# A two-layer hybrid decoder trunk on eight cores: a planner that assumes later DMA landings

## The chip, the cores and the metric

The kernel runs as one program on the 8 cores of one Trainium2 chip. Each core takes one prompt sequence and 16 sample sequences; nothing passes between the cores. The metric is device microseconds of the slowest core for one execution.

## The reference, cut to what matters

```python
# per layer (2 layers), for a prompt (2048 tokens) and 16 samples (8 tokens each) per core
h = modulate(rmsnorm(x, norm_ffn1), sh1, sc1)          # sh, sc, g from silu(c) @ w_ada + b_ada
x = x + 0.5 * g1 * swiglu(h, ffn1_w_gu, ffn1_w_down)   # 1024 -> 2 x 2816 -> 1024
h = modulate(rmsnorm(x, norm_mix), sh2, sc2)
z, xbc, dt_raw, sc_b, sc_c, sc_h, gate_ssd, gate_sc = split(h @ w_in)
xbc_c = silu(causal_dwconv(xbc) + ssd_conv_b)          # state-space branch
y, s_new = ssd_scan(x_heads, dt, a, B, C, s_ssm)       # chunks of 128, carried state
y_ssd = group_rmsnorm((y + d * xh) * silu(z)) @ w_out_ssd
y_sc = (sc_b * causal_dwconv(sc_c * sc_h)) @ w_out_sc  # short-convolution branch
x = x + g2 * ((sigmoid(gate_ssd) * y_ssd + sigmoid(gate_sc) * y_sc) @ w_o)
h = modulate(rmsnorm(x, norm_ffn2), sh3, sc3)
x = x + 0.5 * g3 * swiglu(h, ffn2_w_gu, ffn2_w_down)
# outputs: rmsnorm(x), the new ssm states, the last rows of both convolutions
```

## The kernel before, in words

The activations are held transposed, channels on the partitions. A core's 2176 tokens are five tiles: four prompt tiles of 512 tokens (k = 0 to 3) and one sample tile of 128 tokens (`SMP`). Each layer is an FFN on tiles 2, 3, SMP, an FFN on tiles 0, 1, then the mixing part (`mix_layer`) tile by tile, then a second FFN on the same two groups of tiles. In the FFNs, weights of a gate block and an up block (256 columns each, fp32 in HBM, cast to bf16 by the DMA) are loaded by `wblk` on GpSimd's queue, the down weights by `wload`. The weights of the mixing part are used once per tile, so they are first copied to bf16 in a scratch tensor `wscr` in HBM (`conv_one`, from HBM to HBM on GpSimd's queue, spread over the FFNs and, in layer 0, over the first tile of the mixing part), and then loaded from there by `wmix` on SyncE's queue.

All weight blocks but the down ones share five slots `ws`, in rotation. A load into a slot waits until TensorE has made its last read of the block that was there. The blocks of `w_ada` (72 in all, `mod_block`) go through the same slots, on GpSimd's queue; four of them stand in each of the output projections (phase D) of tiles 0 and 1 of layer 0.

A tile of the mixing part has phase B (projection of xbc and z, 24 groups of 8 matmuls in the 512-token tile, results in PSUM banks 0 to 7 in rotation), phase C (short-convolution branch, 40 groups) and phase D (gates, output projections, 24 groups). Beside phases C and D runs the chunked scan (`chunk_steps`), with its decay rows broadcast from HBM into three buffers `Rb`. Beside the end of phase D of tiles 0, 1, 2 run the 16 sample sequences (`seq_steps`: 6, 5 and 5 of them). A sequence loads its state into one of two buffers `s0A`, adds to it (8 VectorE instructions), stores it (`ssm_s_out`), and its buffer is loaded again for the sequence after next. Loads and stores of it are all on GpSimd's queue. The steps use PSUM banks 4, 6 and 7.

The order of the work on each engine is planned by the program before anything runs. `Prog.op` records every instruction (a group of matmuls is one unit) with its dependencies. `Prog.schedule` makes six passes; each is a `forward` pass, a list schedule which takes for the engine that is free first, among the units whose inputs are there (by the planner's own clock), the one with the earliest `key`; between passes `backward` sets the keys as the latest start of each unit by the same costs. The order with the shortest planned end is the one that `emit` writes into the five in-order instruction streams, with semaphore waits. The planned times themselves are written nowhere: on the chip an instruction runs as soon as its semaphores allow and what stands ahead of it on its engine is done. A DMA is planned so:

```python
if u.dma is not None:                       # forward
    srv = max(t + d + PRE[e], srv) + u.cost
    u.end = srv + POST[e]
...
if u.dma is not None:                       # backward
    srv = max(t + POST[e], srv) + u.cost
    free[e] = max(free[e], t) + u.dur
    rend[u] = srv + PRE[e] + u.dur
```

Here `d` is the issue (`ISSUE`, 0.55 us on GpSimd's queue, 0.1 on SyncE's), `PRE` is 1.6 and 1.5 us, and `cost` is the transfer, fp32 bytes by 337 GB/s (half of that for loads of `wscr`, one and a half times for the copies), one after the other for all queues. `end` is the time from which a unit that depends on the DMA is ready.

Of the kernel before, what the change touches and what calls it, by code (L numbers as in the profile page):

```python
# [85 lines left out]
OVER = {"dve": 0.084, "act": 0.098, "pool": 0.04, "pe": 0.0, "sp": 0.0}  # L86
ISSUE = {"pool": 0.55, "sp": 0.1}
PRE = {"pool": 1.6, "sp": 1.5}
POST = {"pool": 1.6, "sp": 1.1}

LOOK = {"pe": 0.1, "act": 0.1, "dve": 0.1, "pool": 0.1, "sp": 0.0}
TABPEN = 1.0
# [4 lines left out]
class Prog:  # L97
# [89 lines left out]
    def forward(self):  # L187
# [13 lines left out]
        while left:  # L201
# [32 lines left out]
            if u.dma is not None:  # L234
                srv = max(t + d + PRE[e], srv) + u.cost
                u.end = srv + POST[e]
            else:
# [21 lines left out]
    def backward(self, T):  # L259
# [11 lines left out]
        while left:  # L271
# [19 lines left out]
            if u.dma is not None:  # L291
                srv = max(t + POST[e], srv) + u.cost
                free[e] = max(free[e], t) + u.dur
# [1733 lines left out]
```

How the kernel before makes its waits and increments, by code:

```python
    def replay(self, eng, e):  # L329
        for it in self.q[eng]:
            if it[0] == "w":
                e.wait_ge(it[1].h, it[2])
            else:
                ins = it[1](e)
                if it[2] is not None:
                    ins.then_inc(it[2].h, it[3])
```

## Time and profile before

| | |
|---|---|
| median of 2 runs | 3830.16 us (3829.73 to 3830.59) |
| profiled execution, its own time | 3826.63 us |
| span of its slowest core (core 7) | 3825.1 us |
| spans of the 8 cores | 3796.8 to 3825.1 us |
| TensorE busy | 3599.1 us (94%) |
| VectorE, ScalarE, GpSimd busy | 47%, 43%, 21% |

All rows are of core 7, the slowest. Times of windows count from the start of its span. The layers follow in time: first FFN of layer 0 to about 600 us, its mixing part to about 1500, second FFN of layer 0 and first of layer 1 to about 2500, mixing part of layer 1 to about 3350, last FFN to the end. The idle time of TensorE is the window less its busy time.

### The profile page before, as it was taken

The page shows a single profiled execution, that of the slowest core. Times are in us where ns is not written, and L with a number is a line of the kernel's source. Part 1 is how long each engine was busy: PE and PEld are TensorE (multiplying, and loading weights), DVE is VectorE, ACT ScalarE, POOL GpSimd, SP SyncE. Part 2 cuts the span into 40 slices and gives each one's busy share as a digit, 9 for nine tenths or more (in the row PEclk, how much of TensorE's full clock was granted, in tenths as well). Part 3 has the DMA queues.
Part 4 walks back from the last instruction along what each step waited for, and adds up shares of the span by engine and source line. Part 5 has one row for each costly group of instructions (what it writes and reads, how often), then busy time and mean ns, then how long its engine had stood idle before and what let it go on. Part 6 is the DMA issues. An engine that isn't in the chain of part 4 may idle for free.

```text
span 3825.1 us, 66619 instructions; the slowest of 8 cores (3796.8 to 3825.1 us)
## 1 busy us (share of the span) xinstructions
PE 3599.1 (94%) x22436; PEld 1816.7 (47%) x22436; DVE 1797.1 (47%) x3583; ACT 1631.4 (43%) x2765; POOL 787.7 (21%) x1044
## 2 busy tenths in 40 slices
PE   5999998699899899999999999989999999999998
PEld 2544445344444455554445544454444445555443
DVE  3322127558576754333323222376776777432322
ACT  4320128546465655313303211296555657532231
POOL 1111102423333321111111111034241514100000
PEclk9999999899999999999999999999999999999999
DMA  8899673885756435796886656346656553535353
GB/s 185 113 146 176 113 133 113 176 233 174 201 196 193 137 106 134 115 158 114 136 138 113 114 137 122 77 138 182 214 170 215 174 165 122 137 69 96 66 109 82
DMA packets 136349, 544.46 MB, mean 142 GB/s; under 512 B 16000, under 2 KB 19616, under 8 KB 132464
## 3 DMA queue, kind: packets, MB, share of 16 engines
q0 software_dynamic: 76384, 335.54, 45.9%
q1 hardware_dynamic: 59632, 204.66, 16.7%
q8 instruction: 188, 3.08, 0.3%
q14 instruction: 145, 1.19, 0.1%
HBM read 725.98 MB, written 91.05 MB: 214 GB/s over the span
## 4 chain that ended last, share of the span: by engine, by line
PE 70%; DMA 11%; issue 8%; DVE 5%; ACT 4%; POOL 1%; DVEq 0%; ACTq 0%; POOLq 0%; SPq 0%
PE psum L490 70%; DMA ws<-wscr 2%; DMA ws<-w_ada 2%; DMA ssm_s_out<-s0A 2%; DMA ws<-ffn_w_gu 1%; DVE yg L483 1%; DMA wdq<-ffn_w_down 1%; DMA x<-xT_in 1%; DMA s0A<-s0A_in 1%; ACT L467 1%; DVE n_tmp L483 1%; ACT yg L467 0%; ACT E L467 0%; ACT P L467 0%; ACT Q L467 0%
## 5 line engine op out<-in xcount | busy, mean ns | idle before, releaser
L490 PE MATMUL psum<-P,ws 128*128 128x512 bf16 x5120 | 1160.6, 383 | 57.4 <-DMA ws<-wscr 31.7
L490 PE MATMUL psum<-Q,ws 128*128 128x512 bf16 x5120 | 1151.6, 382 | 27.9 <-DMA ws<-wscr 5.2
L490 PEld LDWEIGHTS psum<-P,ws 128*128 128x128 bf16 x5120 | 493.5, 99 | 641.4 <-issue 93.8
L490 PEld LDWEIGHTS psum<-Q,ws 128*128 128x128 bf16 x5120 | 492.0, 98 | 609.5 <-issue 56.2
L490 PE MATMUL psum<-hid,wdq 128*128 128x512 bf16 (+1 forms) x3520 | 662.5, 348 | 5.5 <-DMA wdq<-ffn_w_down 5.5
L474 DVE TENSOR_TENSOR hid<-f_sg,psum 128x512 bf16<-128x512 f32 (+1 forms) x440 | 266.9, 607 | 826.1 <-PE psum L490 787.1
L467 ACT ACTIVATE f_sg<-psum 128x512 f32<-128x512 f32 (+1 forms) x440 | 233.5, 531 | 871.0 <-PE psum L490 852.5
L490 PEld LDWEIGHTS psum<-hid,wdq 128*128 128x128 bf16 x3520 | 313.7, 98 | 334.7 <-issue 11.1
L483 DVE SCALAR_TENSOR_TENSOR x<-psum,modT,x 128x512 f32<-128x512 f32 x192 | 143.8, 750 | 481.1 <-PE psum L490 480.8
L483 DVE SCALAR_TENSOR_TENSOR yg<-psum,xbcv,yg 128x510 f32<-128x510 f32 (+2 forms) x384 | 268.3, 741 | 138.6 <-ACT hist_x L471 132.7
L467 ACT ACT_TABLE_LOAD x209 | 268.1, 1283 | 119.3 <-PE psum L490 98.1
L486 POOL DMA_DIRECT2D ws<-ffn_w_gu x176 | 94.3, 536 | 862.3 <-PE psum L490 859.0
L474 POOL TENSOR_TENSOR E<-tok,Rb 128x512 f32<-128x512 f32 x128 | 132.3, 1040 | 307.0 <-DVE tok L1424 224.2
L467 ACT ACTIVATE n_sq<-x 128x512 bf16<-128x512 f32 x120 | 73.1, 627 | 219.4 <-PE psum L490 114.6
L467 ACT ACTIVATE E<-E 128x1024 f32<-128x1024 f32 (+2 forms) x166 | 159.5, 966 | 14.5 <-POOL E L474 12.0
L474 DVE TENSOR_TENSOR n_tmp<-x,n_rstd 128x512 f32<-128x512 f32 x192 | 137.2, 733 | 50.0 <-ACT n_rstd L467 29.4
L467 ACT ACTIVATE n_tmp<-x 128x512 f32<-128x512 f32 x84 | 51.9, 627 | 220.2 <-DVE x L483 168.0
L486 POOL DMA_DIRECT2D ws<-w_ada x72 | 38.9, 541 | 479.8 <-PE psum L490 471.1
L467 ACT ACTIVATE p_sg<-psum 128x512 f32<-128x512 f32 (+1 forms) x160 | 83.8, 531 | 123.8 <-PE psum L490 101.9
L490 PE MATMUL psum<-m,ws 128*128 128x512 bf16 x512 | 118.9, 385 | 4.2 <-POOL m L474 3.9
L486 POOL DMA_DIRECT2D wdq<-ffn_w_down x64 | 34.4, 539 | 414.0 <-PE psum L490 412.8
L490 PE MATMUL psum<-vT,ws 128*128 128x512 bf16 x512 | 117.7, 379 | 1.1 <-DMA ws<-wscr 1.1
(229 smaller groups left out, 3662.3 us busy)
## 6 DMA issues: line engine op xcount, KB each, us to landing
ws<-wscr SPq DMA_DIRECT2D x352, 512.0 KB, 4.5
ws<-ffn_w_gu POOLq DMA_DIRECT2D x176, 512.0 KB, 8.2
wdq<-ffn_w_down POOLq DMA_DIRECT2D x64, 704.0 KB, 12.8
ws<-w_ada POOLq DMA_DIRECT2D x72, 512.0 KB, 11.3
wscr<-w_in POOLq DMA_DIRECT2D x64, 512.0 KB, 15.0
Rb<-ascr POOLq DMA_DIRECT2D x64, 512.0 KB, 5.9
xscr<-x POOLq DMA_DIRECT2D x8, 2048.0 KB, 10.2
s0A<-s0A_in POOLq DMA_DIRECT2D x32, 512.0 KB, 8.2
```

The costliest lines, as they stand in the source:

```text
L467: P.op("act", lambda e: e.activation(out=out, in_=in_, func=func, **kw), reads=reads, writes=writes, tab=TABF.get(func), dur=0.17 + 0.85e- ...
L474: P.op(eng, lambda e: e.tensor_tensor(out=out, in0=a, in1=b, op=op), reads=reads, writes=writes, n=fsz(out))
L483: P.op("dve", lambda e: e.scalar_tensor_tensor(out=out, in0=a, scalar=s, in1=b, op0=op0, op1=op1, **kw), reads=reads, writes=writes, dur=0 ...
L486: P.op(eng, lambda e: e.dma_start(out=out, in_=in_), reads=reads, writes=writes, dma_sem=sem, cost=max(nel(out), nel(in_)) * 4 * scale / 3 ...
L490: P.op("pe", lambda e: e.matmul(out, lhsT=lhsT, rhs=rhs, start=start, stop=stop), reads=reads, writes=writes, inc=inc, n=k * max(fsz(rhs), ...
```

## The change

One line of constants of the planner is changed: the time from the end of a DMA's transfer until whoever waits for it is ready. It goes from 1.6 to 7.0 us for DMAs of GpSimd's queue and from 1.1 to 5.0 us for those of SyncE's. It is used in `forward` and in `backward`, for every DMA. No instruction is added, removed or altered; what can differ is the order on each engine.

```diff
 ISSUE = {"pool": 0.55, "sp": 0.1}
 PRE = {"pool": 1.6, "sp": 1.5}
-POST = {"pool": 1.6, "sp": 1.1}
+POST = {"pool": 7.0, "sp": 5.0}
```

## Rows read from the trace of the kernel before

**Rows 1.** The page, part 1: busy time by engine.

```profile
PE 3599.1 (94%) x22436; PEld 1816.7 (47%) x22436; DVE 1797.1 (47%) x3583; ACT 1631.4 (43%) x2765; POOL 787.7 (21%) x1044
```

**Rows 2.** Windows: PE, PEld, DVE, ACT, POOL busy, granted clock, DMA share, GB/s.

```profile
0.00:120.00 120.00, 75.09 (x524) 37.91 (x525) 43.49 (x108) 44.05 (x69) 16.39 (x30) 1.00 0.85 167
120.00:600.00 480.00, 466.73 (x2735) 228.98 (x2734) 135.70 (x279) 117.58 (x213) 58.31 (x113) 0.99 0.84 137
600.00:1500.00 900.00, 808.30 (x5404) 420.43 (x5402) 594.00 (x1194) 540.95 (x919) 290.27 (x326) 0.95 0.60 169
1500.00:2500.00 1000.00, 991.05 (x5971) 490.96 (x5969) 293.65 (x596) 251.37 (x430) 111.17 (x213) 1.00 0.70 123
2500.00:3350.00 850.00, 799.90 (x5350) 417.05 (x5349) 591.52 (x1181) 546.92 (x931) 281.21 (x309) 0.97 0.55 168
```

**Rows 3.** Waits of PE, whole span: us in total, times, longest.

```profile
PE psum L490 <- DMA ws<-wscr: 38.0, 10, 17.0
PE psum L490 <- DMA ws<-w_ada: 26.0, 12, 8.6
...
PE psum L490 <- DVE s0A L483: 6.2, 6, 1.5
```

**Rows 4.** Waits of PE, window 600 to 1500.

```profile
PE psum L490 <- DMA ws<-wscr: 32.8, 7, 17.0
PE psum L490 <- DMA ws<-w_ada: 12.3, 3, 8.6
```

**Rows 5.** The page, part 6: DMA issues, count, KB each, median us to landing.

```profile
ws<-wscr SPq DMA_DIRECT2D x352, 512.0 KB, 4.5
ws<-ffn_w_gu POOLq DMA_DIRECT2D x176, 512.0 KB, 8.2
wdq<-ffn_w_down POOLq DMA_DIRECT2D x64, 704.0 KB, 12.8
ws<-w_ada POOLq DMA_DIRECT2D x72, 512.0 KB, 11.3
wscr<-w_in POOLq DMA_DIRECT2D x64, 512.0 KB, 15.0
...
s0A<-s0A_in POOLq DMA_DIRECT2D x32, 512.0 KB, 8.2
ssm_s_out<-s0A POOLq DMA_DIRECT2D x32, 512.0 KB, 6.9
```

**Rows 6.** GpSimd's timeline in the FFN of tiles 0 and 1.

```profile
2340.15 0.55 POOL L486 DMA_DIRECT2D ws<-ffn_w_gu  x1 [10.95 <-PE psum L490]
...
2353.97 0.53 POOL L486 DMA_DIRECT2D ws<-ffn_w_gu  x1 [11.62 <-PE psum L490]
```

**Rows 7.** TensorE's timeline in the mixing part of layer 0.

```profile
688.20 1.90 PE L490 MATMUL psum<-P,ws 128*128 128x512 bf16 x8
...
744.42 3.57 PE L490 MATMUL psum<-P,ws 128*128 128x512 bf16 x8 [17.01 <-DMA ws<-wscr]
```

**Rows 8.** The chain that ended last, at the same place: start us, us.

```profile
696.35 47.82 DMA ws<-wscr
```

**Rows 9.** Waits of PE, window 700 to 760.

```profile
PE psum L490 <- DMA ws<-wscr: 26.0, 5, 17.0
```

**Rows 10.** The chain that ended last, window 985 to 1050.

```profile
1010.92 11.35 DMA ssm_s_out<-s0A
...
1022.98 0.74 POOL s0A L486
...
1024.80 14.90 DMA ws<-w_ada
```

**Rows 11.** TensorE's timeline at the landing of that load.

```profile
1039.94 0.58 PE L490 MATMUL psum<-scT,ws 128*128 128x17 bf16 x16 [8.58 <-DMA ws<-w_ada]
```

**Rows 12.** The tile s0A: its adds, ns min/median/max.

```profile
L483 DVE SCALAR_TENSOR_TENSOR s0A<-s0A,cdA,psum x256: 333/342/349, 767.9 to 3083.8; 128x128 f32<-128x128 f32 x128
```

**Rows 13.** All DMAs into the slots ws.

```profile
DMA to landing us min/median/max: 3.1/6.2/47.8
```

## The prediction

> **What bounds the kernel now.** I read the shares of busy time first, then windows by stage, then TensorE's waits, and last the timelines at its longest waits. TensorE is busy for 3599.1 us of a span of 3825.1 [rows 1], and every other engine for less than half of it. So the time can only move by what happens to TensorE's idle time, 226 us, and the question is where it lies and who ended it. The windows [rows 2] give it by stage (window less busy): start to 120 us 44.9; rest of the first FFN 13.3; mixing part of layer 0 91.7; the FFNs between the layers 9.0; mixing part of layer 1 50.1; the rest, 17, is in the last FFN and its tail. The FFNs are full. What an order can win or lose lies in the two mixing parts, 142 us, and in the start.
>
> Of the idle time, waits that ended with a weight landing are 38.0 us for the loads of wscr and 26.0 for w_ada [rows 3], 64 us together. Of these the mixing part of layer 0 has 32.8 + 12.3 = 45 us [rows 4]. The other 47 us of idle time there, and nearly all of the 50 in layer 1 (where 38.0 - 32.8 = 5 us at most are for wscr), are many short waits for VectorE, ScalarE and GpSimd, and gaps without a releaser.
>
> **What the change does, step by step.** It adds no instruction and no wait, so its direct cost is zero; the planner believes every landing 5.4 us (GpSimd's queue) or 3.9 us (SyncE's) later. The belief before and after, as issue + PRE + transfer + POST, against the measured medians [rows 5]: a gate or up block 0.55 + 1.6 + 3.1 + 1.6 = 6.9, now 12.3, measured 8.2; a w_ada block the same, measured 11.3; a down block 8.0, now 13.4, measured 12.8; a copy into wscr 8.4, now 13.8, measured 15.0; a state load 5.3, now 10.7, measured 8.2; a state store the same, measured 6.9; a load of wscr 4.2, now 8.1, measured 4.5. So the new belief is nearer for three kinds (w_ada, down, copies), the old one for the others, most clearly for the 352 loads of wscr. The new plan is not simply a truer one.
>
> *Step 1, the weight loads in the FFNs.* A load is issued when its slot comes free. Gate loads follow each other every 13.8 us [rows 6], the time of one pair of blocks, and with five slots a block is loaded about one pair ahead. 12.3 us still fits in 13.8, so without w_ada blocks nothing in the plan moves; with a w_ada block and a copy in every pair the planner will see queueing and small gaps. But there is little else that TensorE could do there, and order cannot delay the groups much. I put this at 0, bounds -5 to +10 (of 22 us idle in the two windows from 120 to 600 and 1500 to 2500).
>
> *Step 2, the loads of wscr in the mixing parts.* A group of 8 matmuls takes TensorE 1.90 us [rows 7], less where they run on in each other, and a block has two or more groups, so four other slots give about 14 us from the freeing of a slot to its next use. 8.1 us fits as 4.2 did. SyncE's queue holds hardly anything else, and slots are taken in rotation, so its order can't change much. The great wait here is one load that took 47.8 us from issue to landing [rows 8], while late copies, decay rows and the loads shared the DMA engines; TensorE stood for 17.0 us and its next 8 matmuls took 3.57 us in place of 1.90 [rows 7]. The copies are tied to TensorE's progress and GpSimd's queue takes them when they are ready, in either plan; so I leave this wait as it is: 0, with bounds of -26 (all five waits for wscr between 700 and 760 us gone [rows 9]) and +17 (one more such).
>
> *Step 3, GpSimd's queue.* Here the change should be seen. GpSimd issues in order, and whatever stands behind an issue that waits for a landing waits too. At 1022.98 us it issued a state load that had to wait for the store of the same buffer, 11.35 us from issue to landing where the old plan believed 5.3; behind it stood a w_ada load, issued at 1024.80 and landed 14.9 us later [rows 10]. TensorE waited 8.6 us for it [rows 11]; a group behind such a wait took 1.7 us longer in the other place [rows 7]. With a store of 10.7 us in the plan, the state load is ready later and the w_ada load would go ahead of it; also its own latest start is 5.4 us earlier. I take 8.6 us and 1.7 us of slow matmuls off, and about 4 of the remaining 26.0 - 8.6 = 17 us of waits for w_ada: -14 us. Bounds: 0, if the plan leaves them in the same place, and -26, all waits for w_ada.
>
> *Step 4, all that is reordered without need.* Where a landing is really earlier than planned, TensorE, VectorE and ScalarE have been given work in an order for a later time. On TensorE the pieces of the scan and of the sequences are put before groups that wait for weights, and then the weights are there and the pieces' inputs (VectorE, ScalarE) are not. No row shows what this costs; the idle time of the mixing parts that is not for DMAs, 142 - 45 - 5 = 92 us, is its nearest measure. What stands behind such a wait is everything on TensorE. I take a sixth more, +15 us; bounds -15 (the new order is by chance as much better) and +46 (half as much again).
>
> *Step 5, the state chain.* A buffer's round is store, load, add: its 8 adds are 8 x 0.342 = 2.7 us [rows 12]. The plan saw 5.3 + 5.3 + 2.7 = 13.3 us per two sequences, now 24.1; measured 6.9 + 8.2 + 2.7 = 17.8 by medians [rows 5]. Phase D, 24 groups of up to 1.90 us [rows 7], leaves some 40 us for 5 or 6 sequences, two further rounds: 27 us in the old plan, 48 in the new. So in the new plan this chain becomes the late one and its parts get early keys. That costs other work a place in the queue and gives the chain a prompt start; 0 in the sum, and a rival below.
>
> *Step 6, the start.* It is all loads: x and w_ada on one queue. Each path to the first matmuls has one load, so all keys move alike; 0, bounds -10 and +10.
>
> Sum: 0 + 0 - 14 + 15 + 0 + 0 = about +1 us on the profiled 3826.6 us, which is 3.5 us below the median of the runs; so 3826.6 + 3.5 + 0 to 1 gives 3830 us.
>
> The Trainium skill speaks against the change: "DMA: Bandwidth & Descriptors", section "Anatomy of one DMA", puts what doesn't scale with bytes at about 2.0 us, and the rest at bytes by 436 GB/s. The quickest load into a slot took 3.1 us, the median one 6.2 and the slowest 47.8 [rows 13]; the page's form would be an estimate of 3.2 us for 512 KB, so it holds for the quickest alone. By that rule the new belief is wrong for every DMA and step 3 gives nothing, which is the first slower case below, 3846 us; by the medians it is wrong for about half of them.
>
> **The rivals.**
> *Nothing moves that matters.* Key shifts that are alike for all DMAs leave the order in place wherever TensorE's own work is the longest path. For it: steps 1 and 2 don't bind. It gives 3830 us too, but with the w_ada load still behind the state load. It is told from the forecast by the queue's order alone.
> *Faster.* GpSimd's queue is untangled and the late loads go early: 26 us of w_ada waits and half of the 38 for wscr gone, step 4 at zero: 3830 - 45 = 3785 us. For it: the three DMA kinds for which the new belief is the nearer one are the ones that GpSimd's queue carries beside TensorE's longest waits. Against it: in layer 1 there are no such waits to win, and the largest one is bandwidth.
> *Slower, by needless reordering.* Step 3 gives nothing and step 4 costs 15 to 46: 3846 to 3876 us. For it: the 352 loads of wscr, by far the most common DMA of the mixing parts, are now believed to land at nearly twice their measured time.
> *Slower by more than 2%, the state chain.* If the planner, which sees the chain end late, puts the next tile's phase B groups (banks 4, 6, 7 in rotation) behind steps that wait for the chain, every one of the six changes of tile can stand for a round of store and load, 6.9 + 8.2 = 15.1 us: 6 x 15.1 = 91, giving 3920 us. It decides from the point at which waits of TensorE for the adds on s0A, 6.2 us in 6 waits now [rows 3], go over some 60 us. Against it: the real round is shorter than the new plan believes, so steps come early and not late.
>
> **How the numbers follow.** The forecast with its close neighbour, nothing moves (3815 to 3848 us): 0.33 and 0.17. Faster, 3775 to 3815: 0.20. Slower by reordering, 3848 to 3890: 0.22. State chain, above 3907: 0.06; 0.02 for a like loss between. Faster than 3754 us has no source but all DMA waits gone at once, so 0.01 of the faster case. The range of 3785 to 3880 leaves out the lower quarter of the faster case, the top of the reordering case and the state chain, 2 in 10. A measurement of this kernel can tell about 2%, 77 us, from no change. So faster by over 2% 0.01, slower by over 2% 0.07, within it 0.92.
>
> **What would show the steps.** Step 1: idle time from 1500 to 2500 stays near 9 us. Step 2: the waits for wscr between 700 and 760 us are still there. Step 3: in phase D of tiles 0 and 1 of layer 0 the w_ada loads stand ahead of the state loads on GpSimd's queue and waits for w_ada fall from 26 to about 12 us. Step 4: waits of TensorE for VectorE, ScalarE and GpSimd grow by some 15 us over the two mixing parts. Step 5: waits for s0A stay below 15 us. The prediction is wrong if a new long wait of TensorE appears at a change of tile, or if the collision of copies and loads at 700 us goes away or comes twice, as that alone is worth 26 us.

## The result

| | before | changed |
|---|---|---|
| median of all runs | 3828.34 us (14 runs) | 3817.72 us (15 runs) |
| profiled execution, its own time | 3826.63 us | 3822.94 us |
| mean span of its 8 cores | 3810.8 us | 3803.4 us |

The ratio is 0.9968, 95% interval 0.9958 to 0.9978: 0.3% or 12 us faster. That is inside the predicted range of 3785 to 3880 us and far from a change of 2%. But the forecast was 3830 us, a change of 0 to +1 us, and the interval leaves no room for that. In some executions, which the medians hold, the cores of one die (cores 0 to 3 or 4 to 7) ran at a lower granted clock and took longer; the ratios leave these out, and the spans of the experiments below are means over the cores of dies whose mean granted clock was above 0.98.

The changed kernel in windows by stage, core 7 (columns as in [rows 2]):

```profile
0.00:120.00 120.00, 75.13 (x521) 37.89 (x522) 52.71 (x122) 57.99 (x89) 16.91 (x31) 1.00 0.86 172
120.00:600.00 480.00, 467.11 (x2711) 228.04 (x2709) 123.98 (x262) 99.83 (x191) 58.13 (x111) 0.98 0.82 134
600.00:1500.00 900.00, 823.96 (x5530) 427.31 (x5528) 600.35 (x1213) 574.26 (x954) 292.11 (x329) 0.96 0.64 172
1500.00:2500.00 1000.00, 986.76 (x5899) 486.12 (x5898) 283.34 (x581) 239.93 (x412) 109.49 (x210) 0.99 0.74 120
2500.00:3350.00 850.00, 804.36 (x5374) 418.05 (x5372) 604.23 (x1194) 568.13 (x951) 283.95 (x311) 0.98 0.58 170
```

Idle time of TensorE (window less busy) by stage, before and after: 44.9 and 44.9; 13.3 and 12.9; 91.7 and 76.0; 9.0 and 13.2; 50.1 and 45.6. The start and the first FFNs are where they were, and most of the gain is in the mixing part of layer 0. The span of this core fell by less (3825.1 to 3821.4 us), since TensorE's busy time grew by 7.7 us; the mean span of the eight cores fell by 7.4.

Its waits of TensorE over the whole span, to be held against [rows 3]:

```profile
PE psum L490 <- DMA ws<-wscr: 41.6, 14, 10.6
PE psum L490 <- DVE yg L483: 23.6, 23, 3.6
PE psum L490 <- DMA ws<-w_ada: 13.8, 7, 4.1
...
PE psum L490 <- DVE s0A L483: 1.7, 3, 0.6
```

and those from 600 to 1500 us, against [rows 4]:

```profile
PE psum L490 <- DMA ws<-wscr: 28.1, 9, 10.6
PE psum L490 <- DVE yg L483: 17.0, 13, 3.6
...
PE psum L490 <- DMA ws<-w_ada: 3.5, 2, 3.0
```

Waits for w_ada fell from 26.0 to 13.8 us, and in the mixing part of layer 0 from 12.3 to 3.5. What rose there is a wait for VectorE's convolution (`yg`), which had been, in the kernel before:

```profile
PE psum L490 <- DVE yg L483: 10.3, 8, 3.2
```

In layer 1 (2500 to 3350 us) this core's waits for wscr rose too, from 5.2 to 13.5 us. GpSimd's timeline of the changed kernel at the place of [rows 10]:

```profile
990.14 0.58 POOL L486 DMA_DIRECT2D ws<-w_ada  x1 [0.29 <-issue]
...
1004.70 0.57 POOL L486 DMA_DIRECT2D ws<-w_ada  x1 [0.58 <-PE psum L490]
...
1010.57 0.55 POOL L486 DMA_DIRECT2D ws<-w_ada  x1 [0.91 <-PE psum L490]
...
1017.82 0.90 POOL L486 DMA_DIRECT2D s0A<-s0A_in  x1 [4.80 <-DVE x L483]
```

The last w_ada load of this phase goes out at 1010.57 us, as its slot comes free, and ahead of the state load; in the kernel before it went out at 1024.80, behind a state load that waited for a store. The wait of 8.6 us [rows 11] is gone.

The queue's order alone doesn't explain that. In the kernel before, the slot of this load had come free when TensorE ended the reads of the first block of `w_o`,

```profile
1018.11 3.80 PE L490 MATMUL psum<-m,ws 128*128 128x512 bf16 x16
```

at 1021.9 us. So the state load can have held the w_ada load back for no more than 2.9 us. On cores 1 and 3 of the same execution it was issued 0.9 us after its slot came free, and TensorE still waited 6.7 and 7.6 us for it; on core 4 it was issued 7.1 us after, the latest of all, and TensorE waited 5.4 us. The table has the means of this one load over six cores each (those without gaps in TensorE's records), in us:

| | issued after the slot came free | issue to landing | TensorE ready for it after the slot came free | TensorE waited |
|---|---|---|---|---|
| before | 2.8 | 14.7 | 10.2 | 7.7 |
| changed | 0.6 | 10.2 | 14.4 | 0 |
| experiment 3 (below) | 0.6 | 10.9 | 10.1 | 1.8 |

Three things moved. The load is no longer held. It lands about 4 us sooner; in the kernel before, a state load and a state store had been issued less than 2 us ahead of it on all six cores. And the changed kernel gives TensorE 4 us more of other work before it needs the block. Experiment 3 has the first two without the third, and they took 6 us of the wait, most of it by the landing. Elsewhere GpSimd's queue still stands behind stores: on core 7 its idle time that ended with a landed store was 47.1 us before and 41.7 us after.

One core says little, as the cores differ by 28 us (before) and 39 us (changed) within one execution. Adding up TensorE's waits on each of the eight cores of a profile by who ended them, and dividing by eight, gives a steadier picture (us; the last column is the count of ScalarE's table loads on the page):

| | w_ada | wscr | FFN up and gate | down | VectorE | ScalarE | GpSimd | all | tables |
|---|---|---|---|---|---|---|---|---|---|
| before | 21.3 | 31.8 | 5.3 | 3.9 | 86.7 | 42.3 | 7.9 | 199 | 209 |
| changed | 11.4 | 30.5 | 8.0 | 1.2 | 87.6 | 47.9 | 5.4 | 192 | 221 |

The difference of 7 us is the difference of the mean spans. These are waits alone. Matmuls also ran slower at times: those of 512 columns on a slot's weights took 0.38 us, but some over 0.45 us, and what these took beyond 0.38 us comes to 35.6 us a core before and 37.7 us in the changed kernel.

### The profile page after: what moved, and what is told of

Read it like the earlier page. It is cut to its first block, busy times and chain, and to the rows that moved or that the text cites. A ratio compares the mean times of both kernels' runs of the same rounds, so it can differ in the third digit from the quotient of the medians.

```text
span 3821.4 us, 66594 instructions; the slowest of 8 cores (3782.7 to 3821.4 us)
## 1 busy us (share of the span) xinstructions
PE 3606.8 (94%) x22436; PEld 1814.3 (47%) x22436; DVE 1793.9 (47%) x3583; ACT 1653.4 (43%) x2777; POOL 791.0 (21%) x1044
## 3 DMA queue, kind: packets, MB, share of 16 engines
q0 software_dynamic: 76384, 335.54, 48.1%
## 4 chain that ended last, share of the span: by engine, by line
PE 76%; DMA 7%; issue 7%; DVE 6%; ACT 4%; POOL 1%; DVEq 0%; ACTq 0%; SPq 0%; POOLq 0%
PE psum L490 75%; DMA ws<-wscr 4%; DVE yg L483 2%; DVE n_tmp L474 1%; DMA wdq<-ffn_w_down 1%; DMA xscr<-x 1%; DMA x<-xT_in 1%; DMA ws<-ffn_w_gu 0%; ACT L467 0%; DVE n_tmp L483 0%; ACT P L467 0%; DMA s0A<-s0A_in 0%; DMA ws<-w_ada 0%; DVE MT L474 0%; ACT n_rstd L467 0%
## 5 line engine op out<-in xcount | busy, mean ns | idle before, releaser
L490 PE MATMUL psum<-P,ws 128*128 128x512 bf16 x5120 | 1161.1, 383 | 41.2 <-DVE yg L483 14.9
L490 PE MATMUL psum<-Q,ws 128*128 128x512 bf16 x5120 | 1156.9, 383 | 39.6 <-DMA ws<-wscr 13.5
L483 DVE SCALAR_TENSOR_TENSOR yg<-psum,xbcv,yg 128x511 f32<-128x511 f32 (+2 forms) x384 | 276.9, 741 | 120.3 <-ACT hist_x L471 108.1
L490 PE MATMUL psum<-vT,ws 128*128 128x512 bf16 x512 | 122.5, 389 | 14.2 <-DMA ws<-wscr 13.8
## 6 DMA issues: line engine op xcount, KB each, us to landing
wdq<-ffn_w_down POOLq DMA_DIRECT2D x64, 704.0 KB, 12.5
ws<-w_ada POOLq DMA_DIRECT2D x72, 512.0 KB, 10.8
wscr<-w_in POOLq DMA_DIRECT2D x64, 512.0 KB, 14.9
xscr<-x POOLq DMA_DIRECT2D x8, 2048.0 KB, 12.9
```

The lines of the kernel that those rows point to most:

```text
L483: P.op("dve", lambda e: e.scalar_tensor_tensor(out=out, in0=a, scalar=s, in1=b, op0=op0, op1=op1, **kw), reads=reads, writes=writes, dur=0 ...
L490: P.op("pe", lambda e: e.matmul(out, lhsT=lhsT, rhs=rhs, start=start, stop=stop), reads=reads, writes=writes, inc=inc, n=k * max(fsz(rhs), ...
```

## The experiments

The first four kernels, the next four and the last four each shared a chip and the runs of before on it. Two measures are given. The ratio is that of whole executions, each as long as its slowest core. The span is the mean span defined with the result, less the same for before on that chip, in us; its 95% interval is 2 to 5 us to either side. The two disagree most in experiment 1, 25 us slower by the ratio and 1 by the span, and I go by the span. The span depends a little on where the line is drawn: with dies above 0.975 counted, experiment 10 stands at +15.1 and experiment 12 at -16.1.

| | edit | ratio (interval) | span against before | w_ada | wscr | VectorE | ScalarE | tables |
|---|---|---|---|---|---|---|---|---|
| 1 | GpSimd's later only | 1.0065 (1.0027 to 1.0103) | +0.8 | 10.0 | 29.1 | 84.2 | 54.5 | 227 |
| 2 | SyncE's later only | 1.0023 (1.0000 to 1.0046) | +11.8 | 22.8 | 17.5 | 94.7 | 49.9 | 202 |
| 3 | state stores later only | 0.9917 (0.9879 to 0.9954) | -28.4 | 14.4 | 32.4 | 74.0 | 38.7 | 205 |
| 4 | 1.7 and 1.2 | 0.9974 (0.9950 to 0.9998) | -9.5 | 21.3 | 26.8 | 85.6 | 46.1 | 198 |
| 5 | the change again | 0.9992 (0.9963 to 1.0022) | -6.3 | 12.4 | 27.8 | 85.6 | 47.5 | 221 |
| 6 | 7.1 and 5.1 | 0.9987 (0.9957 to 1.0017) | -5.1 | 11.1 | 23.4 | 86.3 | 56.0 | 217 |
| 7 | 1.5 and 1.0 | 1.0020 (0.9994 to 1.0047) | +4.6 | 21.5 | 27.8 | 90.7 | 43.2 | 218 |
| 8 | state stores later, 1.7 and 1.2 | 0.9959 (0.9943 to 0.9974) | -19.4 | 16.3 | 35.5 | 78.7 | 38.3 | 202 |
| 9 | forward passes only | 0.9965 (0.9949 to 0.9981) | -9.6 | 11.6 | 20.6 | 85.1 | 53.2 | 218 |
| 10 | backward passes only | 1.0062 (1.0040 to 1.0083) | +11.9 | 17.6 | 39.1 | 81.9 | 49.5 | 216 |
| 11 | state stores later by 10.8 | 1.0015 (1.0003 to 1.0027) | +6.4 | 13.8 | 44.1 | 73.7 | 42.1 | 204 |
| 12 | as 3, late copies in the FFNs | 0.9944 (0.9926 to 0.9962) | -17.7 | 15.3 | 16.4 | 65.6 | 38.8 | 209 |

The four columns of waits are means over the eight cores of the one profiled execution, to be held against 21.3, 31.8, 86.7 and 42.3 us in the kernel before. How far such a column moves by itself is seen in experiment 5, the changed kernel once more: by 1.0, 2.7, 2.0 and 0.4 us. The kernel before has one profile, with a mean span of 3810.8 us, against 3800.4 to 3808.1 us on the three chips of the experiments; so small differences in waits mean nothing. The profile of experiment 12 had granted clocks of 0.93 to 0.95 on all cores, the others 0.97 or more, and its waits are to be taken with care.

**1 and 2, the two halves.**

```diff
-POST = {"pool": 1.6, "sp": 1.1}
+POST = {"pool": 7.0, "sp": 1.1}      # experiment 1
+POST = {"pool": 1.6, "sp": 5.0}      # experiment 2
```

> Only GpSimd's landings are planned later (7.0, SyncE's stay at 1.1). Theory A, the gain of 0.3% is the untangling of GpSimd's queue: all of it is here, ratio 0.996 to 0.998, waits of TensorE for w_ada between 12 and 16 us as in the changed kernel. Theory B, the time is scatter between plans and has no one cause: ratio anywhere from 0.995 to 1.005, and not the sum of parts. Theory C, what counts is the later landing of the wscr loads: ratio 1.000 within 0.001.

> Only SyncE's landings are planned later (5.0, GpSimd's stay at 1.6). Theory A: no gain, or a small loss by needless reordering, ratio 1.000 to 1.004, waits for w_ada stay at 20 to 30 us. Theory B: anywhere from 0.995 to 1.005. Theory C: ratio 0.996 to 0.998.

GpSimd's half alone takes the w_ada waits down to 10.0 us, so what shortens these waits is in that half. But it does not have the gain: +0.8 us in span. Waits for ScalarE rose from 42.3 to 54.5 us, with 18 more table loads, yet all waits together are 9 us lower than in the profile of before, so where the time went is not shown. SyncE's half takes the waits for wscr from 31.8 to 17.5 us and has as much more for VectorE (+8) and ScalarE (+8); the span is 12 us longer, which the sum of its waits, the same as before's, doesn't explain either. Core 7 of the two, to be read against [rows 3]:

```profile
PE psum L490 <- DMA ws<-wscr: 29.2, 9, 8.6
...
PE psum L490 <- DMA ws<-w_ada: 12.2, 6, 3.3
```

```profile
PE psum L490 <- DVE yg L483: 32.6, 23, 4.7
PE psum L490 <- DMA ws<-w_ada: 20.8, 6, 10.5
PE psum L490 <- DMA ws<-wscr: 18.2, 7, 7.2
```

The parts, +0.8 and +11.8, don't add up to the whole, -6.3. So theory A (the gain is GpSimd's queue) explains a wait and not the time: its ratio of 0.996 to 0.998 for experiment 1 was missed. Theory C falls. Theory B (scatter) is left, though the ratio of experiment 1, 1.0065, is beyond even its bound of 1.005.

**4, 6 and 7, changes without meaning.**

```diff
-POST = {"pool": 1.6, "sp": 1.1}
+POST = {"pool": 1.7, "sp": 1.2}      # experiment 4
+POST = {"pool": 7.1, "sp": 5.1}      # experiment 6
+POST = {"pool": 1.5, "sp": 1.0}      # experiment 7
```

> A change without meaning: 1.7 in place of 1.6 and 1.2 in place of 1.1. It measures how far two plans differ that rest on the same belief. Theory A: ratio within 0.001 of 1. Theory B: the order of hundreds of instructions changes all the same, and the ratio is off 1 by 0.001 to 0.004, as much as the change under study.

> The constants of the changed kernel with a change without meaning: 7.1 and 5.1 in place of 7.0 and 5.0. Theory A, the later belief is worth 0.3% by itself: within 3 us of the changed kernel. Theory B, the time is scatter between plans of some 10 us: it differs from the changed kernel by 5 to 20 us, either way.

> The constants of before with a change without meaning downwards: 1.5 and 1.0. Theory A: within 3 us of before. Theory B: differs from before by 5 to 20 us, either way; if it is faster too, as the jitter upwards was by 9 us, the plan of before is a poor draw among its like.

A tenth of a microsecond in the planner's constants gives -9.5 us upwards and +4.6 us downwards. TensorE's order on core 7, written as some 3450 lines of up to 8 matmuls of one kind, differs between experiment 4 and the kernel before by 568 lines taken out or put in. So three plans that rest on the same belief spread over 14 us, more than the change itself moved. At the later constants the two plans stand together, -6.3 and -5.1, as theory A had it and not theory B; that is one pair only. What is stable in all six profiles is the wait for w_ada: 21.3, 21.3 and 21.5 us with the early landings, 12.4 and 11.1 (and 11.4 in the first profile) with the late ones. Core 7 of the jitter upwards, with the long wait still there:

```profile
PE psum L490 <- DMA ws<-w_ada: 25.6, 11, 10.0
```

**5, the changed kernel once more.**

> The changed kernel once more, beside its neighbours on one chip. Both theories: mean span of the cores of undisturbed dies 5 to 12 us under that of before.

It was 6.3 us faster in span, as expected; by whole executions the ratio, 0.9992, can't be told from 1.

**3, 8 and 11, the stores alone.** The planner gets a time of its own for the 32 stores of sequence states; everything else is as before.

```diff
-                u.end = srv + POST[e]
+                u.end = srv + POST[e] + u.xtra
...
-                srv = max(t + POST[e], srv) + u.cost
+                srv = max(t + POST[e] + u.xtra, srv) + u.cost
...
-  dma("pool", ssm_s_out[l, b]..., sA[:], osem[f"s0A{q}"], reads=rA, writes=[R_out])
+  dma("pool", ssm_s_out[l, b]..., sA[:], osem[f"s0A{q}"], reads=rA, writes=[R_out], xtra=5.4)
```

Experiment 8 is the same on 1.7 and 1.2, experiment 11 has 10.8 in place of 5.4.

> The constants of before, and only the 32 stores of the sequence states are planned to land 5.4 us later. Theory A: state loads, which wait for these stores, are planned later, so the w_ada loads go ahead of them; waits for w_ada fall by 8 us or more against before and the ratio is 0.997 to 0.998. Theory B: anywhere from 0.995 to 1.005, whatever becomes of the w_ada waits. If the wait of 8.6 us goes and the time stays, what it freed was taken by another wait.

> The stores of the sequence states planned 5.4 us later, which gave 28 us, now on the jittered constants 1.7 and 1.2. If the later stores are worth something by themselves, the two plans with it stand together, 18 us or more under the two without it (before and the first jitter). If the 28 us was a lucky plan, it falls back to within 10 us of the first jitter.

> The stores of the sequence states planned 10.8 us later in place of 5.4. If a later belief for the stores is what gave 28 and 19 us, this plan too stands 15 us or more under before, as a third draw of the same kind. If those were lucky draws, it is within 10 us of before.

With nothing but these stores planned later, the w_ada waits fall by 7 us (21.3 to 14.4), so where the state loads and stores stand on GpSimd's queue does decide it, as step 3 said; the table with the result shows that this works more by the landing than by the held issue. Core 7 of experiment 3:

```profile
PE psum L490 <- DMA ws<-wscr: 35.4, 10, 7.4
...
PE psum L490 <- DMA ws<-w_ada: 11.8, 9, 3.7
```

The time fell by 28 us, more than either theory had allowed and the best of all kernels here, and by 19 us in its jittered twin. VectorE's waits are 8 to 13 us lower in both. That these 20 us belong to the later stores did not hold up. The twin is only 9.9 us under the first jitter, within the 10 us that its forecast had named as the sign of a lucky plan. With 10.8 us the w_ada waits are as low (13.8) and VectorE's as low (73.7), yet waits for wscr are 44.1 us and the kernel is 6.4 us slower than before, again on the side of luck by its forecast. Its slow matmuls weigh more than its waits there: 48.1 us a core by the measure used with the result, against 35.6 before and 34.0 in experiment 3. Two of three draws were good; whether the belief or the draw did it stays open.

**9 and 10, ready times or keys.** The constants for `forward` and `backward` are parted.

```diff
+POSTF = {"pool": 7.0, "sp": 5.0}     # experiment 9, POST as before; in 10 the two are exchanged
...
-                u.end = srv + POST[e]
+                u.end = srv + POSTF[e]
```

> The later landings are used in the forward passes alone; the keys come from backward passes with the constants of before. If the change works by moving what waits for a landing behind what does not (ready times), waits of TensorE for w_ada are at 10 to 15 us here, as in the changed kernel, and the mean span of undisturbed dies is 0 to 12 us under before. If it works by the keys, they stay above 20 us. By scatter alone the time may be off either by 10 us.

> The later landings set the keys alone; the forward passes believe the constants of before. If ready times are what counts, waits for w_ada stay above 20 us; if the keys count, they fall to 10 to 15 us. Time within 10 us of before either way.

Forward alone has the low w_ada waits (11.6) and a gain (-9.6 us, ratio 0.9965, near the change's own 0.9968). Backward alone has 17.6 us, between the two forecasts, and loses 12 us, a little more than forecast, with waits for wscr up to 39.1. On core 7 the waits for w_ada were 13.0 and 24.6 us. So what shortens these waits is mostly that the planner sees later when something is ready, and puts it behind what is ready sooner; earlier keys do a part of it. Each of the two is one plan, and their times are not further apart from before than plans scatter, so what keys or ready times are worth in time is not shown.

**12, the copies that met the loads.** On top of experiment 3:

```diff
-            for l, e in ((0, 0), (1, 0), (1, 1)):
+            for l, e in ((0, 0), (0, 1), (1, 0), (1, 1)):
...
-        conv_rate[0] = 0.9 if l == 0 else 0.62
+        conv_rate[0] = 1.25 if l == 0 else 0.62
```

> The stores planned 5.4 us later, and the twelve late copies of layer 0 go into the FFNs ahead of the mixing part (1.25 copies a step in place of 0.9) and no longer into its first tile. If the wait of 17 us and its neighbours at 700 to 760 us come from these copies, waits of TensorE for wscr fall by 15 us or more against the same kernel with the copies in their old place, and waits for FFN weights rise by less than 10; mean span 10 to 20 us under that kernel, 35 us or more under before. If the loads of wscr were late for another reason, they stay at 30 us.

Waits for wscr were 16.4 us against 32.4 in experiment 3, a fall of the size expected; waits for the down weights of the FFNs rose from 3.3 to 11.2. But the profiled execution had a lower granted clock, and a slower TensorE leaves weights more time, so these waits are a hint and no proof. The time answers the other half: -17.7 us against before, not the -35 expected, and no better than experiment 3 without the move. So no gain from moving the copies is shown, and I can't say how much of the 11 us between the two is one more draw of a plan.

## Why the prediction was right, and which step missed

*The beliefs.* One reading of its rows was off: for the state loads too the new belief is the nearer one (10.7 against 5.3, measured 8.2), so for four kinds and not three.

*What bounds the kernel.* Right in the main: by span all twelve kernels stayed within 30 us of before, and the kernels with fewer waits were the faster ones. What it left out is that an order also changes how many matmuls run slow, by up to 12.5 us a core (experiment 11).

*Step 1, the FFN loads, 0.* Idle time from 1500 to 2500 us went from 9.0 to 13.2, within its bounds; over eight cores gate and up waits rose by 2.7 and down waits fell by 2.7. That order could not cost much in the FFNs was true of the loads and not of the engines, as step 4 shows.

*Step 2, the loads of wscr, 0.* 31.8 to 30.5 us over eight cores. The collision is still there: from 700 to 760 us core 7 of the changed kernel waited

```profile
PE psum L490 <- DMA ws<-wscr: 13.8, 2, 10.6
```

where it had 26.0 [rows 9]; from 600 to 700 us these waits rose from 4.2 to 7.6 us. Its slowest load took 40.9 us to land. That an order can't change much here was too strong: experiments 2 and 9 had waits for wscr of 17.5 and 20.6 us, though experiment 2 gained no time by it.

*Step 3, GpSimd's queue, -14 us.* Right in place and nearly in size: -12.2 us on core 7, -9.9 over eight cores, the last w_ada load ahead of the state load, and experiments 1, 3 and 9 reproduce the fall while 4 and 7 do not. The mechanism was right in part. The held issue was at most 2.9 of the 8.6 us; more came from the landing, 14.9 us with a state load and store just ahead, and in the changed kernel from TensorE's order, which needs the block later. The prediction had all of it as the hold.

*Step 4, needless reordering, +15 us.* This is the step that missed. Waits for VectorE, ScalarE and GpSimd together rose from 86.7 + 42.3 + 7.9 = 136.9 to 87.6 + 47.9 + 5.4 = 140.9 us, so 4 and not 15 (1.6 in the profile of experiment 5). And they did not rise where the step had put them. Over eight cores, the windows from 600 to 1500 and from 2450 to 3350 us, the mixing parts, went from 95.6 to 85.0 us, and everything outside them, mostly the FFNs, from 41.3 to 55.9. So in the mixing parts the new order was the better one by 11 us, and the price was paid in the FFNs, where the prediction had set 0. The sum with measured terms is -10 + 4 - 1 = -7 us, the difference of the mean spans, where the forecast had +1. The basis of the term was wrong as well: it was treated as the price of a false belief, while the jitters show a spread of 14 us with next to no change of belief, and no sum of terms can be held to better than that. That +1 was near the time is in part luck: two terms of 14 and 15 us cancelled, and the second was not there.

*Step 5, the state chain.* Waits for s0A fell from 6.2 to 1.7 us; the rival of 3920 us has nothing for it. *Step 6, the start.* 44.9 us idle in both.

*The rule of the single DMA.* The Trainium skill ("DMA: Bandwidth & Descriptors", section "Anatomy of one DMA — SWDGE (gpsimd) path") puts the fixed cost of a DMA at about 2.0 us. It is a section on GpSimd's path, and the load of 3.1 us that the prediction held against it is one of SyncE's queue; the quickest block load on GpSimd's queue took 5.0 us in both kernels. The medians of 10.8 us for w_ada and 7.5 for gate and up blocks in the changed kernel, two kinds of the same size on the same queue, say that here the traffic around a load, more than a fixed cost, sets when it lands. By the rule step 3 would have given nothing; the waits for w_ada fell by 9.9 us a core. That speaks against the rule as a planner's cost in this kernel, not as a statement on a single DMA.

*The range.* It held the time. The case it fell in is the forecast's own band, 3815 to 3848 us, at its lower edge. That the changed order is really better than its like, by more than a plan's luck, is not shown: by span it stands 6 us under one draw of the old belief, 11 under another and 3 above the third.

## What to carry to other kernels

Before a planner's constant is credited with a gain, change it by an amount that means nothing and see how far the time moves; here 0.1 us moved it by 10 us, as much as the change. What does carry over is the single wait that can be followed. An urgent load behind other DMAs of its queue can lose time in two ways, by a held issue and by a later landing; look at both before one is named the cause, here by a second core on which nothing was held. A planner puts such a load in the right place only if it believes landings to be as late as they are. Read how late from the trace kind by kind; a single later constant for all kinds moved waits from the mixing parts into the FFNs.

## What was unexpected of the hardware

Loads of a block landed in 3.1 to 47.8 us [rows 13], and one load of wscr took 40.9 us in the changed kernel too, so the place where copies and loads meet is not a property of one order.

A long wait costs more than itself. The matmuls behind the wait of 17.0 us [rows 7] were slow because the granted clock was at 0.50, the lower of its two levels (1.2 and 2.4 GHz), until about 750 us (columns as in [rows 2]):

```profile
744.00:750.00 6.00, 5.58 (x17) 2.31 (x18) 1.29 (x3) 1.92 (x3) 0.00 (x0) 0.50 0.73 277
751.00:757.00 6.00, 6.00 (x71) 3.75 (x71) 4.91 (x7) 2.33 (x4) 0.00 (x0) 1.00 0.30 87
```

And the kernel before differed from chip to chip: mean spans of 3800.4, 3800.6 and 3808.1 us, 8 us apart, two thirds of the effect under study (each chip was used at another time, so chip and time are not separated). Without the runs of before on the same chip none of these experiments could be read.
